# Convolutional layer: channel projections from split weights in three passes, with GpSimd, ScalarE and VectorE sharing the side work differently

**Profile.** The page is one execution under the profiler, slowest core; times in us unless marked ns, Lnnn a source line. Parts: engine busy times, 40 slices in busy tenths (PEclk is TensorE's granted clock), DMA queues, the critical chain, the costliest instruction groups (busy, mean ns, idle before and its releaser), DMA issues.

```text
span 2001.5 us, 25938 instructions
## 1 busy us (share of the span) xinstructions
PE 1921.3 (96%) x9260; PEld 1604.7 (80%) x9260; DVE 1533.4 (77%) x1806; ACT 1231.3 (62%) x1411; POOL 185.7 (9%) x241
## 2 busy tenths in 40 slices
PE   8999988899989899999989999999999999999998
PEld 7877877678768788888868888888888888888887
DVE  7765976858567654446878888888888888888887
ACT  6561145745654544344857777777777777777775
POOL 5013401314011000000020000000000000000000
PEclk9999999999999999999999999999999999999999
DMA  8423233324325255554459999999999999999995
GB/s 346 148 85 106 94 127 142 127 86 172 142 72 181 87 210 188 189 189 148 168 207 379 376 370 378 367 395 367 386 379 372 381 357 397 372 371 385 365 391 219
DMA packets 73945, 511.58 MB, mean 256 GB/s; under 512 B 9088, under 2 KB 9088, under 8 KB 13952
## 3 DMA queue, kind: packets, MB, share of 16 engines
q1 hardware_dynamic: 70736, 498.87, 65.5%
q0 software_dynamic: 3120, 11.54, 1.9%
HBM read 503.03 MB, written 7.34 MB: 255 GB/s over the span
## 4 chain that ended last, share of the span: by engine, by line
PE 84%; DVE 8%; ACT 5%; issue 2%; POOL 1%; DMA 0%; SPq 0%; DVEq 0%; ACTq 0%; POOLq 0%
PE psum L1035 25%; PE psum L1037 24%; PE psum L1036 24%; PE psum L1971 4%; DVE low L1002 3%; ACT high L999 2%; PE psum L1979 1%; PE psum L3547 1%; ACT h L1707 1%; PE psum L1987 0%; DVE small L1751 0%; PE psum L1579 0%; PE psum L1156 0%; ACT arena L2034 0%; PE psum L3501 0%
## 5 line engine op out<-in xcount | busy, mean ns | idle before, releaser
L1002 DVE TENSOR_TENSOR low<-raw,high 128x2048 fp32r<-128x2048 f32 x459 | 1046.5, 2286 | 279.3 <-ACT high L999 275.7
L999 ACT ACTIVATE high<-raw 128x2048 fp32r<-128x2048 f32 x459 | 876.4, 1911 | 358.5 <-PE psum L1037 339.5
L1035 PE MATMUL psum<-high,yT_high 128*128 128x512 f32 (+1 forms) x1672 | 664.4, 397 | 18.9 <-DVE yT_low L2121 6.0
L1037 PE MATMUL psum<-high,yT_low 128*128 128x512 f32 (+1 forms) x1672 | 653.8, 391 | 0.0
L1036 PE MATMUL psum<-low,yT_high 128*128 128x512 f32 (+1 forms) x1672 | 652.5, 390 | 0.0
L1035 PEld LDWEIGHTS psum<-high,yT_high 128*128 128x128 f32 x1672 | 315.7, 189 | 87.3 <-issue 15.7
L1037 PEld LDWEIGHTS psum<-high,yT_low 128*128 128x128 f32 x1672 | 315.4, 189 | 66.8
L1036 PEld LDWEIGHTS psum<-low,yT_high 128*128 128x128 f32 x1672 | 316.0, 189 | 61.2
L1035 PE MATMUL psum<-high,hT_high 128*128 128x512 f32 (+2 forms) x560 | 219.8, 393 | 1.6 <-DVE low L1019 0.9
L1037 PE MATMUL psum<-high,hT_low 128*128 128x512 f32 (+2 forms) x560 | 216.7, 387 | 0.0
L1036 PE MATMUL psum<-low,hT_high 128*128 128x512 f32 (+2 forms) x560 | 216.6, 387 | 0.0
(11 more groups left out here) (387 smaller groups left out, 1653.0 us busy)
## 6 DMA issues: line engine op xcount, KB each, us to landing
raw<-in_moe_weights SPq DMA_DIRECT2D x336, 1024.0 KB, 6.0
raw<-in_weights SPq DMA_DIRECT2D x132, 1024.0 KB, 4.9
raw<-in_weights SPq DMA_DIRECT2D x2, 896.0 KB, 4.5
raw<-in_weights SPq DMA_DIRECT2D x2, 768.0 KB, 7.9
x<-in_x SPq DMA_DIRECT2D x2, 512.0 KB, 4.0
raw<-in_weights SPq DMA_DIRECT2D x2, 512.0 KB, 3.6
base<-x POOLq DMA_DIRECT2D x1, 1024.0 KB, 6.4
rows<-arena POOLq DMA_DIRECT2D x1, 1024.0 KB, 5.2
```

Source lines behind the costliest of these rows:

```text
L999: eng.activation(high, raw, ACT.Copy).then_inc(k.high_ready, 1)
L1002: eng.tensor_tensor(low, raw, high.bitcast(F32), ALU.subtract).then_inc(k.low_ready, 1)
L1035: pe.matmul(out, lhs.high, rhs.high, start=start, stop=False)
L1037: return pe.matmul(out, lhs.low, rhs.high, start=False, stop=stop)
```

**Starting point.**

- median of 3 runs: 2002.68 us (2002.28 to 2004.05)
- profiled execution: 2003.27 us, span 2001.5 us
- TensorE matmul busy: 1921.3 us (96%)
- VectorE busy: 1533.4 us (77%)
- ScalarE busy: 1231.3 us (62%)
- GpSimd busy: 185.7 us (9%)
- the layer's products, first start to last end: 165.9 to 274.2 us

**Reference program.**

```python
h = rms_norm(x, b_norm_g)                       # (256, 1024)
a, g, gate = split(h @ b_w_in + b_b_in, 3)      # three projections of 1024 channels
u = a * sigmoid(g)
conv = causal_depthwise_conv(u, b_conv_w) + b_conv_b    # 31 taps for each channel
y = silu(layer_norm(conv, b_ln_g, b_ln_b)) * silu(gate)
x = x + y @ b_w_out
```

**Patch.** The 12 products of layer b go through the split: `channel_product`, which other layers use, runs them in three passes. ScalarE writes all their high parts. The low parts of ten of the twelve granules, and of the first three of the four of `b_w_out`, are written by a new GpSimd function; VectorE keeps the others. The diagonals move from GpSimd to ScalarE. The norm ahead of the layer now writes high (ScalarE) and low (VectorE) parts of `hT`, where each had evicted half of it. TensorE's taps are done in the order of pairs 1, 2, 3, 0; for pairs 1 to 3 they start the sum (ScalarE evicts them with the bias) and VectorE adds its own taps to that, for pair 0 they are added at the end. The last product runs after the squares. VectorE makes the next pair's gate at tap 21 and no longer at 25.

```diff
-NEXT_GATE = 25
+NEXT_GATE = 21
 def b_order():
-    for i in range(len(B_PRODUCTS)):
+    for i in range(len(B_PRODUCTS) - 1):
         order.append(("product", i))
-        if i % 2 == 1 and 3 <= i < 10:
-            order.append(("taps", i // 2 - 1))
+        if i % 2 == 1 and 3 <= i < 8:
+            order.append(("taps", i // 2))
+        if i == 7:
+            order.append(("taps", 0))
...
-                whole(w["b_w_in"][0], D * kind + 2 * P * pair, 2 * P, (layer, "product", i), plain=True)
+                whole(w["b_w_in"][0], D * kind + 2 * P * pair, 2 * P, (layer, "product", i), pool=i >= 2)
             out(layer, w["b_w_out"][0])
+            for granule in granules[-4:-1]:
+                granule.pool = True
...
+def pool_low(k, pool, g):
+    granule = k.granules[g]
+    n, slot = granule.shape[0] * granule.shape[1], granule.number % SPLIT
+    pool.wait_ge(k.high_ready, granule.number + 1)
+    pool.tensor_tensor(k.low[:, slot, 0:n], k.raw[:, g % RAW, 0:n], k.high[:, slot, 0:n].bitcast(F32), ALU.subtract)\
+        .then_inc(k.pool_low_ready, 1)
...
+def b_diagonals(k, act, b, i):
+    pair = TAPS_ORDER[i]
+    if i >= 2:
+        k.wait_filled(act, ("b", "taps", TAPS_ORDER[i - 2]))
+    for half in range(2):
+        for tap in range(TENSOR_TAPS):
+            last = act.activation(b.diagonals[i % 2][:, half, tap, :], k.ident, ACT.Copy, scale=k.column("b_conv_w", 2 * pair + half, tap))
+    last.then_inc(k.b_diagonals, 1)
...
+def b_begin_conv(k, act, b, pair):
+    name = ("b", "taps", pair)
+    k.wait_filled(act, name)
+    for half in range(2):
+        c = 2 * pair + half
+        last = act.activation(b.conv[:, c, :], k.bank(name)[:, SEQ * half:SEQ * (half + 1)], ACT.Identity, bias=k.column("b_conv_b", c))
+    k.release(last, name)
...
         if kind == "product":
-            for half in range(2):
-                for c in range(KC):
-                    wait_normed(k, pe, c // 2 + 1)
-                    last = pe.matmul(k.bank(name)[:, SEQ * half:SEQ * (half + 1)], w[:, c, P * half:P * (half + 1)], b.hT[:, c, :],
-                                     start=(c == 0), stop=(c == KC - 1))
+            channel_product(k, pe, name, k.first_granule["b"] + i)
...
+    channel_product(k, pe, LAST_PRODUCT, k.first_granule["b"] + LAST_PRODUCT[2])
     out_tensor(k, pe, "b", k.b_mixed)
...
+    for i in range(len(B_PRODUCTS) - 1):
+        ahead(k, act, ("b", "product", i))
+        if i in (2, 4, 6, 7):
+            b_diagonals(k, act, b, (2, 4, 6, 7).index(i))
+        if i in (4, 6, 8):
+            b_begin_conv(k, act, b, i // 2 - 1)
+        if B_PRODUCTS[i][0] != 0:
+            gate_product(i)
...
+            if n == 3:
+                gate_product(LAST_PRODUCT[2])
+                ahead(k, act, ("b", "out", 0), 1)
```

More of the change, by code:

```diff
@@ L238 @@
 TENSOR_TAPS = 7
-NEXT_GATE = 25
+NEXT_GATE = 21
 def b_order():
     order = []
-    for i in range(len(B_PRODUCTS)):
+    for i in range(len(B_PRODUCTS) - 1):
         order.append(("product", i))
-        if i % 2 == 1 and 3 <= i < 10:
-            order.append(("taps", i // 2 - 1))
-    return order
+        if i % 2 == 1 and 3 <= i < 8:
+            order.append(("taps", i // 2))
+        if i == 7:
+            order.append(("taps", 0))
+    return order
+TAPS_ORDER = [i for kind, i in b_order() if kind == "taps"]
+LAST_PRODUCT = ("b", "product", len(B_PRODUCTS) - 1)
 def c_order():
@@ L403, in norm @@
         for i in range(2 if n in RAW_NORMS else 0, 4):
-            banks.plan(("norm", n, i), parts=n != 1)
+            banks.plan(("norm", n, i), parts=True)
     def a_attention(layer):
@@ L479, in plan_banks @@
     banks.plan(("b", "squares"), Banks.LONG)
+    banks.plan(LAST_PRODUCT)
     out("b")
@@ L522, with __init__ @@
 class Granule:
-    def __init__(self, src, shape, last, step, plain=False):
-        self.src, self.shape, self.last, self.step, self.plain = src, shape, last, step, plain
+    def __init__(self, src, shape, last, step, plain=False, pool=False):
+        self.src, self.shape, self.last, self.step, self.plain, self.pool = src, shape, last, step, plain, pool
         self.number = 0
+        self.lows = 0
 def packed(a):
@@ L566, in in_pieces, with whole @@
             in_piece(a, layer, kind, u, half, 512 * u)
-    def whole(a, col, n, last, plain=False):
-        granules.append(Granule(rows(a, 0, a.shape[0] // P, col, n), (a.shape[0] // P, n), last, banks.order[last], plain))
+    def whole(a, col, n, last, pool=False):
+        granules.append(Granule(rows(a, 0, a.shape[0] // P, col, n), (a.shape[0] // P, n), last, banks.order[last], pool=pool))
     def out(layer, a):
@@ L651, in plan_granules @@
         granule.number = before.number + (not before.plain)
+    for pool in (False, True):
+        for i, granule in enumerate(granule for granule in granules if granule.pool == pool and not granule.plain):
+            granule.lows = i
     return granules, first, halves
@@ L778, in __init__ @@
         self.low_ready = sem("low_ready")
+        self.pool_low_ready = sem("pool_low_ready")
         self.first_high = sem("first_high")
@@ L959, in sync_weights @@
             else:
-                sp.wait_ge(k.low_ready, before.number + 1)
+                wait_low(k, sp, before)
         c, n = granule.shape
@@ L971, in ahead @@
         granule = k.granules[g]
-        if not granule.plain:
+        if not granule.plain and not (engine == "dve" and granule.pool):
             n = granule.number
@@ L1020, in split_first_piece, with wait_low @@
     k.split_so_far["act" if eng is k.nc.scalar else "dve"] = g + 1
+def wait_low(k, eng, granule):
+    eng.wait_ge(k.pool_low_ready if granule.pool else k.low_ready, granule.lows + 1)
 def wait_split(k, pe, g):
-    pe.wait_ge(k.low_ready, k.granules[g].number + 1)
+    wait_low(k, pe, k.granules[g])
+def pool_low(k, pool, g):
[4 more added lines that the diff above has]
+        .then_inc(k.pool_low_ready, 1)
 def granule_parts(k, g, c):
@@ L1199, in tiled_scalar @@
     first_rows_squares(k, act, layer)
-    if n == 4:
+    if n in (1, 4):
         ahead(k, act, k.banks.ticks[(layer, "out", 0, 1)], 1)
@@ L1283, in norm_scalar @@
         name = ("norm", n, i)
-        if n == 1 and i % 2 == 0:
-            continue
         k.wait_filled(act, name)
@@ L1288, in norm_scalar @@
             src = k.bank(name)[:, SEQ * (c % 2):SEQ * (c % 2 + 1)]
[L1289 to L1294, removed]
+            last = act.activation(k.hT.high[:, c, :], src, ACT.Copy, scale=k.column(gain[0], c, gain[1]))
+        last.then_inc(k.part_ready, 1)
     ahead(k, act, ("norm", n, 3))
@@ L1327, in norm_vector @@
         name = ("norm", n, i)
-        if n == 1 and i % 2 == 1:
-            continue
         k.wait_filled(v, name)
-        if n != 1:
-            k.wait_part(v, name)
+        k.wait_part(v, name)
         for c in (2 * i, 2 * i + 1):
             src = k.bank(name)[:, SEQ * (c % 2):SEQ * (c % 2 + 1)]
[L1335 to L1339, removed]
+            last = v.scalar_tensor_tensor(k.hT.low[:, c, :], src, k.column(gain[0], c, gain[1]),
+                                          k.hT.high[:, c, :].bitcast(F32), ALU.mult, ALU.subtract)
         k.release(last, name)
@@ L1931, in b_buffers @@
     b.squares = k.carve(KC, SEQ)
-    b.hT = b.squares
     b.gate_in = k.carve(2, 2 * SEQ)
@@ L1943, in b_pool @@
 def b_pool(k, pool):
[L1945 to L1950, removed]
-        for half in range(2):
[L1952 to L1955, removed]
+    for g in range(k.first_granule["b"], k.first_granule["c"]):
+        if k.granules[g].pool:
+            pool_low(k, pool, g)
+def b_diagonals(k, act, b, i):
[13 more added lines that the diff above has]
+    k.release(last, name)
 def b_tensor(k, pe):
@@ L1963, in b_tensor @@
         if kind == "product":
[L1964 to L1968, removed]
-                for c in range(KC):
-                    wait_normed(k, pe, c // 2 + 1)
-                    last = pe.matmul(k.bank(name)[:, SEQ * half:SEQ * (half + 1)], w[:, c, P * half:P * (half + 1)], b.hT[:, c, :],
-                                     start=(c == 0), stop=(c == KC - 1))
-        else:
-            pe.wait_ge(k.b_diagonals, i + 1)
+            channel_product(k, pe, name, k.first_granule["b"] + i)
+        else:
+            at = TAPS_ORDER.index(i)
+            pe.wait_ge(k.b_diagonals, at + 1)
             pe.wait_ge(k.b_pair_done, i + 1)
@@ L1978, in b_tensor @@
                 for tap in range(TENSOR_TAPS):
-                    last = pe.matmul(k.bank(name)[:, SEQ * half:SEQ * (half + 1)], b.diagonals[i % 2][:, half, tap, :],
+                    last = pe.matmul(k.bank(name)[:, SEQ * half:SEQ * (half + 1)], b.diagonals[at % 2][:, half, tap, :],
                                      b.padded[:, 2 * i + half, tap:tap + SEQ], start=(tap == 0), stop=(tap == TENSOR_TAPS - 1))
[L1981 to L1988, removed]
+            k.fill(last, name)
+    k.take(pe, ("b", "sum"))
```

(45 more changed lines are left out.)

**Estimate beforehand.** The prediction took TensorE and VectorE, both full in layer b, as the bound. Mean 10 us earlier, 3 us given back, about 7.5 us gained with what VectorE no longer splits: 1995.3 us, range 1988.5 to 2002.5.

**Effect.** The kernel now needs 1.2% more time.

| | before | after |
|---|---|---|
| median | 2003.37 us (2002.28 to 2008.53, 4 runs) | 2029.83 us (2029.49 to 2031.94, 4 runs) |
| ratio to before | | 1.0123 (95% interval 1.0109 to 1.0137) |
| span of the profiled execution | 2001.5 us | 2028.3 us |
| VectorE busy | 1533.4 us | 1566.6 us |
| GpSimd busy | 185.7 us | 234.0 us |

The kernel is 26 us slower. 24 us of that are there when layer b's last low part is written; the rest follows behind and isn't put down to a line here.

What follows compares the result with a forecast made beforehand.

Steps and rivals of the forecast that it cites:

- TensorE and VectorE are both full in layer b and finish together: Layer b before: TensorE's chain has no gap from 165.87 us to the mean at 274.18; VectorE is busy 9.86 of 10 us.
- a product falls from 6.9 to 5.45 us: TensorE in layer b: 48 split matmuls of 0.114 us per product; eleven products and the taps end some 22 us earlier.
- VectorE's first gate comes 2 us sooner: Start of VectorE's work in layer b: its first gate comes about 2 us sooner, one of its gains.
- it ends near 261 us: VectorE in layer b, from 179 us: about 78 us of taps, 3.5 of gates, 0.8 of adding; end near 261.
- 3 us of waiting: VectorE's gates in layer b wait for products behind GpSimd: 3 us added, mean near 264, 10 us earlier.
- The norm in two steps: Norm ahead of layer b: together with ScalarE's early high parts it gives back about 1 us.
- the last product's gate and high part: Among the serial units of ScalarE and VectorE ending at 298.76 us: 0.84 + 1.9 us, about 2 us given back.
- GpSimd needs 7.7 us for a low part: GpSimd in layer b: 3.85 us per 1024 columns, ten low parts 77 us, just inside the stretch; named the risk.
- The strongest way to the other side: GpSimd beside full VectorE: 11 us or more per low part, products wait, about 2012 us; slower given chance 0.10.

**Why the prediction was wrong.**

The main cause: the low parts that GpSimd now computes read SBUF, and while such an instruction runs, VectorE's instructions with two inputs in SBUF stand still, and, as the lengths of GpSimd's records show, the other way round. With all of the change in place but only one column computed by GpSimd, the kernel took 1996.42 us; with the full 2048 columns 2029.83 us. With GpSimd filling the same parts with zeros three times, 5.5 us each, it took 2000.18 us. And ten reads of 1680 columns by GpSimd, added to the kernel before with nothing else of the change, made that one 25 us slower. So it is neither the length of GpSimd's work nor the rest of the change, but its reads.

The Trainium skill, page "SBUF — State Buffer", section "Who interferes with whom", states it as a rule: the two engines share a pair of ports, a VectorE instruction with two SBUF inputs contends with a GpSimd instruction that reads SBUF but not with one that only writes, and the one that comes second is blocked until the first is through. The runs agree: 5.4 us one-input reads held taps up to 3.86 us, fills of 1.81 us held none. In one thing they go beyond it: a GpSimd read that had to wait wasn't let in when the tap ahead of it ended, but waited through some ten of them (4.36 us for a single column).

Point by point:

- *TensorE and VectorE are both full in layer b and finish together, a product falls from 6.9 to 5.45 us, VectorE's first gate comes 2 us sooner and it ends near 261 us, 3 us of waiting put the mean near 264.* Without the contention the number nearly held: with GpSimd's low parts cut to a column the mean started at 264.92 us. The way there was in part another, and that is luck. VectorE was done at 263.0 us and TensorE came last: its products took 5.75 us each (17.26 us for the last three), and it had stood idle for 6.1 us ahead of its taps, at the last of them behind the high part and the diagonals that ScalarE now writes. The first gate was at 182.25 us (180.56 in the changed kernel, 181.03 before): little was gained there, as the layer itself began later. And before, VectorE had not been full throughout: it waited 4.5 us for a high part ahead of 254.4 us.
- *The norm in two steps gives back 1 us, the last product's gate and high part among the last units 2 us.* In the changed kernel the first product starts at 167.08 us, before at 165.87: 1.2 us. From the mean's start to the end of the last low part of `yT` it is 27.8 us in the one-column kernel, 26.3 before: 1.5 us. (The prediction took 298.76 us for the end of the units before; the last low part starts at 300.01.) That kernel's 1996.42 us lie 1 us from the predicted 1995.3. The forecast time was thus about that of a kernel whose GpSimd does its part without touching VectorE.
- *GpSimd needs 7.7 us for a low part, ten of them fit just inside the stretch.* This is the step that failed. It treated GpSimd's work as time that only the products wait for, and put its cost to VectorE at nothing. The size was wrong in the safe direction, 4.5 us at the least in place of 7.7 (doubled from a row of 1024 columns with a mean of 3.85; the Trainium skill, page "GPSIMD Engine Reference", section "Elementwise — side-by-side cycle accounting", has 4.497 us for an add of this size, which the trace's 4.505 agrees with). What was missing is the effect on the other engine. The taps' 190 instructions took 103.7 us, with one column 75.6: 28.1 us longer. Seven of the thirteen low parts were at work among the taps (those begun at 182.50, 189.12 and 194.01 us and the pairs from 224.02 and 243.40), 31.5 us at 4.5 each. Two of the following units' instructions stood still as well (4.79 us in place of 0.42, and 3.75 in place of 0.42). Against the one-column kernel that moves the mean by 25.5 us (27.3 counted from the layer's first product, which started at 168.92 us there and at 167.08 in the changed kernel) and the last low part of `yT` by 32 us; the times differ by 33 us.
- *The strongest way to the other side: beside a full VectorE GpSimd needs 11 us or more each, products wait, 2012 us.* Right that the two engines meet, and some of GpSimd's records do reach 16.4 us. But the larger part went the other way, from GpSimd to VectorE, and no price had been set on it. Late products were the smaller part: GpSimd's waits and the taps that TensorE did at half clock (8.78 us in place of 6.04, at a granted clock of 0.61 between 200 and 215 us, after it had stood idle for 14.8 us, the next gate coming late behind held taps) cost VectorE 1.8 us of waiting.
- *What the trace of the kernel before could tell of it.* It could mislead: there GpSimd's diagonals, 128 columns each, ran beside a full VectorE that kept its 25 or 26 instructions in 10 us. Short reads were squeezed in; that said nothing on reads of 2048 columns. But it could warn by GpSimd's own pace: 19 of them in the 10 us in which VectorE stood idle (170:180), 11 in 9.1 us beside VectorE (200:210).

**What to carry to other kernels.**

Before work is moved to an idle GpSimd, look at what VectorE does in that stretch: if its instructions take two inputs from SBUF, nearly each microsecond in which GpSimd reads SBUF is a microsecond taken from VectorE, idle as GpSimd may look (30.2 us of added reads made the taps 24.4 us longer). Price such a move as if both engines were one; here thirteen low parts of 4.5 us on GpSimd made a slower kernel (2029.83 us) than the same thirteen on VectorE at 2.29 us (2025.01 us). In a profile the sign of it is an instruction whose median is unchanged and whose maximum has grown to the length of the other engine's instruction, at an unchanged busy share.

**What the runs showed of the hardware that was not expected.**

- **VectorE's dense stream can starve GpSimd's reads, however short.** In the kernel where GpSimd subtracts a single column, that instruction took 0.18 to 6.22 us, for instance:

```profile
210.04 4.36 POOL L1050 TENSOR_TENSOR low<-raw,high 128x1 fp32r<-128x1 f32 x1 [13.87 <-ACT high L1013]
230.08 4.36 POOL L1050 TENSOR_TENSOR low<-raw,high 128x1 fp32r<-128x1 f32 x1 [14.82 <-ACT high L1013]
```

- **It gets in where VectorE takes an input from PSUM.** These two records end at 214.40 and 234.44 us, and 0.14 to 0.15 us ahead of that VectorE began a gate, an instruction with one input in PSUM:

```profile
214.25 0.88 DVE L2098 SCALAR_TENSOR_TENSOR arena<-psum,const,arena 128x256 f32<-128x256 f32 x2
234.30 0.87 DVE L2098 SCALAR_TENSOR_TENSOR arena<-psum,const,arena 128x256 f32<-128x256 f32 x2
```

  The other two one-column records of over 3 us end in the same way, at 194.36 us (gate at 194.23) and 262.38 (an addition from PSUM at 262.25). In the changed kernel one low part's record begins at 243.40 us and lasts 16.26. It ends at 259.66; 4.5 us earlier, at 255.2, VectorE began a gate as well:

```profile
243.40 16.26 POOL L1050 TENSOR_TENSOR low<-raw,high 128x2048 fp32r<-128x2048 f32 x1 [6.61 <-ACT high L1013]
```

```profile
255.21 0.86 DVE L2098 SCALAR_TENSOR_TENSOR arena<-psum,const,arena 128x256 f32<-128x256 f32 x2
```

  The records from 224.02 (8.06 us, gate at 227.59) and from 278.71 (16.4 us, an addition from PSUM at 290.65) fit in the same way, if the last 4.5 us of each are its work and the rest is waiting. At 189.12 and 194.01, however, GpSimd came in at once amid taps; what decides that, no run here tells.
- **VectorE's instructions with one input in PSUM aren't held up.** While GpSimd was at work from 290.6 to 295.1 us, by the same reading, VectorE's subtractions of the mean ran at their usual 0.41 us:

```profile
L2143 DVE TENSOR_TENSOR arena<-arena,psum x8: 410/412/422, 292.4 to 294.7; 128x256 f32<-128x256 f32 x8
```

- **A tap with a single SBUF input can be held too.** In the kernel before, with ten such subtractions by GpSimd added, the first tap of a block, a `tensor_scalar` with one tensor from SBUF to SBUF, took up to 3.64 us (0.47 at most without them). The Trainium skill, page "SBUF — State Buffer", section "Who interferes with whom", says that this operation can run in a mode that uses both ports, and that it then contends; the number fits, though no run here shows the mode itself.
- **On GpSimd a multiplication by a constant of 2048 columns took 5.36 us at the least, a subtraction of two tensors 4.5 us and a fill 1.8 us.** The form with one input was slower than the one with two.
